# Products of the identity at the heads of stages, in a two-block model on one core

### What does this kernel compute?

```python
def hybrid_mixer(h, w_in, ssm_p, lru_p, ret_p, rwkv_p, w_branch, w_out, cos, sin):
    b, s, _ = h.shape
    proj = h @ w_in
    ...
    ys = jnp.stack([y_ssd, y_lru, y_ret, y_rwkv], axis=2)
    branch = jnp.einsum('bsmw,mwd->bsmd', ys, w_branch)
    gates = jax.nn.sigmoid(gate_logits.astype(F32)).reshape(b, s, N_BRANCH, D_MODEL)
    merged = jnp.sum(gates * branch.astype(F32), axis=2).astype(h.dtype)
    return merged @ w_out

def conv_ffn(h, w_up, conv_w, conv_b, w_down):
    u = causal_dwconv(h @ w_up, conv_w, conv_b)
    val, gt = jnp.split(u, 2, axis=-1)
    return (jax.nn.silu(gt) * val) @ w_down

def second_block(x, c, ctx, c_ctx, w_mod, ...):
    ...
        h = modulate(rms_norm_2(x, norm_mix[li]), sh1, sc1)
        hc = modulate(rms_norm_2(ctx, norm_mix[li]), sh1c, sc1c)
        y, y_c = token_mixer(h, hc, w_in[li], conv_qkv[li], a_log[li], dt_bias[li], gdn_norm[li],
                             na_rpb[li], w_out[li], need_ctx)
        x = x + gt1 * y
        h2 = modulate(rms_norm_2(x, norm_ffn[li]), sh2, sc2)
        x = x + gt2 * expert_choice_ffn(h2, w_router[li], w_gate[li], w_up[li], w_down[li])
```

### What does the change do?

Each stage's program for TensorE now begins with a call that takes the next number from a list of 22 and issues so many products of the 128 x 128 identity with itself (128 columns, float32) into the first columns of bank 0. No semaphore is waited for or raised. Fourteen numbers of the list are above zero, from 2 to 12; they sum to 71. The call stands at the head of all eleven functions that make stages; three of its eleven places are shown.

```diff
@@ -187,6 +187,7 @@
         self.n_rms = 0
+        self.spare_products = [0, 2, 3, 2, 2, 0, 0, 7, 2, 10, 0, 9, 0, 7, 7, 12, 0, 0, 3, 3, 0, 2]
         self.out_done = self.sem("out_done")
@@ -226,6 +227,11 @@
     def bank(self, b):
         return self.ps[:, b, :]
+
+    def keep_busy(self):
+
+        for _ in range(self.spare_products.pop(0)):
+            self.nc.tensor.matmul(self.bank(0)[:, 0:P], self.const("ident"), self.const("ident"), start=True, stop=True)
@@ -411,6 +417,7 @@
         @block.tensor
         def _(pe):
+            k.keep_busy()
             g = piece0
...
```

### Where does the old version spend its time?

The page is one execution under the profiler, slowest core; times in us unless marked ns, Lnnn a source line. Parts: engine busy times, 40 slices in busy tenths (PEclk is TensorE's granted clock), DMA queues, the critical chain, the costliest instruction groups (busy, mean ns, idle before and its releaser), DMA issues. The chain is left out here.

```text
span 3147.7 us, 52360 instructions
## 1 busy us (share of the span) xinstructions
PE 2949.8 (94%) x22150; PEld 2057.6 (65%) x22150; DVE 1545.0 (49%) x2520; ACT 587.9 (19%) x1102; POOL 865.7 (28%) x591
## 2 busy tenths in 40 slices
PE   9999999998999889999999998999878898999998
PEld 6855856896887678757566686677767744443433
DVE  5764746336465466544777664764544332111112
ACT  2142040003000433211000002221443311110101
POOL 1121122111121445211799791011255310000000
PEclk9999999999999899999999999999999999999999
DMA  4342223221331000032344453132200017999996
GB/s 165 93 164 71 89 81 113 74 74 41 115 94 53 3 3 4 36 129 79 120 128 145 145 167 90 57 94 80 68 16 3 22 70 279 372 409 409 409 409 267
DMA packets 122230, 412.64 MB, mean 131 GB/s; under 512 B 13568, under 2 KB 21376, under 8 KB 121744
## 3 DMA queue, kind: packets, MB, share of 16 engines
q1 hardware_dynamic: 112784, 373.64, 33.6%
q0 software_dynamic: 9216, 35.66, 3.5%
HBM read 404.97 MB, written 4.28 MB: 130 GB/s over the span
## 5 line engine op out<-in xcount | busy, mean ns | idle before, releaser
L947 PE MATMUL ps<-arena 128*128 128x256 f32 x4760 | 1044.4, 381 | 18.0 <-PEq L905 6.8
L947 PEld LDWEIGHTS ps<-arena 128*128 128x128 f32 x4760 | 898.8, 191 | 174.0 <-issue 43.9
L1003 PE MATMUL ps<-arena 128*128 128x512 f32 (+1 forms) x752 | 291.6, 546 | 10.4 <-DVE arena L1342 7.3
L885 POOL TENSOR_TENSOR arena<-arena 128x512 f32<-128x512 f32 x68 | 94.2, 1385 | 557.1 <-DVE arena L903 190.5
L1003 PEld LDWEIGHTS ps<-arena 128*128 128x128 f32 x752 | 144.3, 193 | 149.7 <-issue 139.0
L3936 PE MATMUL ps<-arena 128*64 128x512 f32 x1024 | 224.9, 594 | 10.6 <-DMA arena<-in_w_up 8.2
L891 POOL TENSOR_TENSOR arena<-arena 128x512 f32<-128x512 f32 x68 | 86.4, 1270 | 484.2 <-PE ps L947 484.2
L1247 DVE TENSOR_TENSOR arena<-ps,arena 128x256 f32<-128x256 f32 x85 | 36.1, 425 | 331.0 <-PE ps L947 330.0
L1178 DVE SCALAR_TENSOR_TENSOR arena<-ps,params,arena 128x511 f32<-128x511 f32 (+4 forms) x266 | 190.7, 717 | 13.5 <-ACT arena L1079 4.4
L4080 POOL TENSOR_SCALAR arena<-arena,small 128x1024 f32<-128x1024 f32 x64 | 191.3, 2989 | 11.5 <-DMA arena<-in_w_mod 7.9
L3936 PEld LDWEIGHTS ps<-arena 128*64 128x64 f32 x1024 | 83.7, 137 | 150.3 <-issue 149.8
(11 more groups left out here) (459 smaller groups left out, 4001.6 us busy)
## 6 DMA issues: line engine op xcount, KB each, us to landing
arena<-in_w_in SPq DMA_DIRECT2D x166, 512.0 KB, 3.7
arena<-in_w_gate SPq DMA_DIRECT2D x128, 512.0 KB, 15.4
arena<-in_w_up SPq DMA_DIRECT2D x128, 512.0 KB, 15.3
arena<-in_w_down SPq DMA_DIRECT2D x128, 512.0 KB, 15.4
arena<-in_w_mod POOLq DMA_DIRECT2D x48, 512.0 KB, 4.3
arena<-in_ffn_up SPq DMA_DIRECT2D x44, 512.0 KB, 4.0
arena<-in_w_branch SPq DMA_DIRECT2D x32, 512.0 KB, 3.6
arena<-spill POOLq DMA_DIRECT2D x16, 640.0 KB, 5.6
```

The source lines that it names most:

```text
L885: vec.tensor_tensor(plane(u, n), part(u, 1, 0), part(u, 1, 1), ALU.add).then_inc(sem, 1)
L947: last = nc.tensor.matmul(k.bank(b)[:, 0:HT], lhs[:, q * P:(q + 1) * P], rhs[:, q, :], start=(first and q == 0), stop=(q == 3), skip_group ...
L1003: last = nc.tensor.matmul(out[0:j["m"], 0:j["n"]], w[:, q * m:(q + 1) * m], j["rhs"](q), start=(n == 0), stop=(n == kn - 1))
```

### How fast was the old version?

| | |
|---|---|
| time before, median of 3 runs | 3146.2 us (3142.13 to 3154.13) |
| profiled execution | 3149.86 us, span 3147.7 us |
| mean granted clock of TensorE | 0.979 |
| TensorE products (PE) | 2949.8 us busy, 94%, 22150 instructions |
| TensorE weight loads (PEld) | 2057.6 us, 65% |
| VectorE (DVE) | 1545.0 us, 49% |
| ScalarE (ACT) | 587.9 us, 19% |
| GpSimd (POOL) | 865.7 us, 28% |

### Faster or slower?

The kernel needs nearly the same time, 0.28% more.

| | before | after |
|---|---|---|
| median | 3146.49 us (3142.13 to 3154.13, 10 runs) | 3156.39 us (3150.33 to 3167.51, 10 runs) |
| ratio, 95% interval | | 1.0028 (1.0016 to 1.0041) |
| span of the profiled execution | 3147.7 us | 3154.4 us |
| TensorE busy, records of products | 2949.8 us, 22150 | 2961.6 us, 22292 |
| mean granted clock | 0.979 | 0.980 |

The change made the kernel slower by 9.9 us, 0.3%: single runs of the two kernels overlap, but the interval of the ratio lies clear of 1. It is less than half a per cent, and past the upper end of the range that was given (3153 us).

The account below looks back on a forecast made before the run. The prediction took TensorE, busy 94% of the span, to bound the kernel nearly everywhere. +4 us for the products and -6 us for the clock gave -2 us: 3144 us, range 3136 to 3153, no change beyond 0.5%.

Parts of the forecast that it names:

- the +4 us: At the stage heads: 71 added products cost at most 8.1 us of TensorE time, half taken as hidden.
- the products cannot fill the idle time: At 753.5 us: the idle 3.28 us end with VectorE's last operation, and the products can only come after that.
- The price of a product: On TensorE at the full clock: 7.31 us / 64 = 0.114 us per product of 128 columns, 8.1 us for 71.
- Half of it is hidden: At stages beginning with halved products: waits for VectorE's sums hide part; half of the 8.1 us was taken.
- The clock's return: At some four heads like 753.5 us (2.8 us): denser work may bring the higher clock back earlier, -6 us.
- The prediction's strongest other side: Every head: clock low, products 0.23 us each, nothing hidden, no clock return; +16 us, 3162 us; chance of slower 0.03.

### Why was the prediction wrong?

The prediction was 3144 us, no change: +4 us for the 71 products (0.114 us each, 8.1 us, half of it hidden) and -6 us for the clock. It came out at 3156.39 us, 0.3% slower than before. The step that failed is the +4 us, in its price and in its hidden half: in the trace TensorE's own work at the heads of the stages began 19.0 us later in all.

**The main cause.** The products wait in line. A stage's engines start only when the last engine of the stage before is done, so the idle time at a head lies ahead of the new products and is not filled by them: at the merge of retention 3.28 us before and 3.28 us after, with ten products of 3.78 us behind it. Over all stages the heads grew by 19.0 us in the trace and 12.3 us came back as shorter work. The medians differ by 9.9 us, the two profiled runs by 6.7. Two runs show the cause: with all numbers tripled the kernel took 3192.29 us, 0.25 us for each further product; with 51 of the 71 products moved to the end of the stage before, ahead of the barrier, it took 3143.14 us, a ratio of 0.9991 (0.9981 to 1.0002) to the kernel before. Number and shape of the products were the same (41 of the moved ones write bank 7 in place of bank 0), so it is the place that costs.

**That the products cannot fill the idle time** was said, from VectorE's last operation and the start of the stage, and it held at all nine heads where the stage's own work could have begun at once.

**The price of a product failed, by a factor of two.** The prediction read a row of the trace before, 64 records of 128 columns in 7.31 us, as 64 products and took 0.114 us for each, 8.1 us for 71. A float32 product of this kernel leaves two records (71 gave 142), so the price at the full clock is 2 x 0.114 = 0.23 us, and 71 cost 16.2 us at least. The seven products ahead of the projections of retention, at the full clock, delayed the own work by 1.64 us, 0.234 us each. Where the clock was low the price was higher still, from 0.31 us (2.16 us for seven at the output projection) to 0.43 us (5.19 us for twelve at the down projection). Counting the instructions of one known loop against the "x" of its row would have shown it beforehand. The Trainium skill, "FP8 and Floating Point Precision", section "TensorE Precision Notes", says that true FP32 takes four passes. The trace agrees: 0.23 us for 128 columns at 2.4 GHz is 4.3 cycles a column.

**"Half of it is hidden" failed too.** A stage with halved products first needs sums that VectorE makes until 5.2 us after the head, and the prediction held 16 products of 0.217 us, 3.5 us, against them. With two records each those 16 products need 6.9 us, so TensorE is the slower side and next to nothing is hidden: at the projections of retention the own work became 0.34 us shorter, behind seven products and behind 21. Hidden were otherwise only the products at five heads where the first own product waited for another engine: 18 products lengthened those heads by 0.50 us together. The other 53 lengthened theirs by 18.5 us. A kernel with those 18 alone took 3141.9 us against 3145.54 us, so they cost nothing.

**The clock's return was put at 6 us**, and the sign was right. In the traces the work of the stages shrank by 12.3 us, with 3.06 us of it at the merge of retention, where 2.8 us had been forecast from the clock; there that step was right, since the same work took 97.32 us, 2.72 us less than before, with the products ahead of the barrier and the granted clock at 1.00. But ten products took 3.78 us there, most of them at the lower clock, to win these 3.06 us: the clock does not pay for products that stand in line. Nor did the low clock go away: the time at it was 134.3 us in the trace before and 131.3 us after, 13.7 us of it now on the new products, and the mean granted clock was 0.980 both over 21 runs of the kernel before and over the ten runs after. The return depends on where the stretches of low clock fall later in the kernel: gated delta attention took 5.7 us longer in the trace after, and 2.8 us less in the kernel with 18 products, which has the same three at that stage's head. So a sum per stage from one trace of each kernel is not safe to a few us; the medians are what holds.

**The prediction's strongest other side**, 3162 us, took 0.23 us for a product at the low clock (that is the price at the full clock) and no return. It was nearer to the outcome than the forecast.

Not settled: whether keeping the clock up at the heads is worth anything in the end. With the products before the barrier no low-clock stretch is left at the heads of the merge of retention, the delta rule, the output projection and down, and still the time does not differ from that of the kernel before beyond the interval.

### What carries over to other kernels?

Work that is to fill idle time has to stand ahead of the wait that makes the idle time, here at the end of the old stage's program rather than at the head of the new one; look at which instruction of the engine precedes the gap. Before a price per instruction is taken from a row, hold its count against the program's own count, since one float32 product can be two records. A gap that ends with the engine's own sequencer at a block's exit is a barrier, and whatever is put behind it is added to the time, where the stage's own work could have begun there; a gap that ends with another engine's operation inside the block has room.

### What did the hardware show?

A few products in line shortened a stretch of low clock that had begun at one head: at the merge of retention the own work ran at the higher level from its start behind ten products, and took 96.98 us against 100.04. More of them gave nothing more: behind thirty it took 96.99 us. At the head of the down projection they did not: twelve products, 5.2 us, ran nearly all at the lower level, and the granted clock of the 8 us around them was 0.59, against 0.79 before. Ahead of the barrier at the merge of retention, 2.39 us of products in an idle time that was 3.28 us long kept the granted clock at 1.00 there, against 0.70 without them. The lowered clock taken away at four heads did not show in the total: two kernels, one with and one without those products ahead of the barrier, spent 120.6 and 120.0 us at the low clock in their traces, and took 3143.14 and 3141.9 us.
